# A streaming encoder layer: feed-forward three steps behind its block, weight conversions spread over three steps

## The diff under test

- The feed-forward of block n-3 is the fill of step n, from step 4 on; steps 1 to 3 have none. The tail does the feed-forwards of the sample block and of blocks 6, 7 and 8, and the transposes for them.
- A block's residual is stored to the output in HBM after its output projection and loaded again for its feed-forward (a ring of six tiles, as before).
- Modulation and conversions of output weights are spread over steps 0, 1 and 2; the pieces move to step 4. Three staging buffers for loads instead of four, four for stores instead of two.
- The gate g2 is multiplied onto the product of the second feed-forward matmul; one copy of w_ffn_out is stored instead of two, each scaled. The sample's copy of the scaled w_out stays in SBUF.
- The converted input weights are written where block 0 reads them, and stored to HBM from there by four large DMAs.
- Vectors come as rows and are transposed by one matmul; the rotary tables are scaled step by step on POOL instead of being stored to HBM and reloaded.

```diff
--- before.py
+++ after.py
+LAG = 3
...
+SB = again(0, 33)
+TAIL = [again(n, 34 + 4 * i) for i, n in enumerate(range(10 - LAG, NBLK))]
+FORDER = BL[1:9 - LAG] + [SB, BL[9 - LAG]] + TAIL
+PF = LAG + 1
...
-        self.X = BL[n + 1] if n + 1 < NBLK else SB if n + 1 == NBLK else None
-        passes = [BL[n - 1]] if 2 <= n < NBLK else [SB, BL[8]] if n == NBLK else []
-        self.b0 = len(USE)
+        self.X = [BL[n + 1]] if n + 1 < NBLK else [SB] if n + 1 == NBLK else TAIL
+        self.P = BL[n - LAG] if n > LAG else None
+        self.b0, self.o0 = len(USE), COUNT["o"]
         self.segs, self.total = [], 0
-        for kind, B in [(k, B) for B in passes for k in "GO"] + ([("X", self.X)] if self.X else []):
+        if n < NBLK:
+            order = ([("G", self.P), ("O", self.P)] if self.P else []) + [("X", self.X[0])]
+        else:
+            order = [("G", SB), ("O", SB)]
+            for i, B in enumerate([self.P] + TAIL):
+                order += [("G", B)] + [("X", B2) for B2 in TAIL[i:i + 1]] + [("O", B)]
...
+XSEQ = []
+for _n in range(NBLK):
+    XSEQ += [("x", BL[_n], _t) for _t in range(BL[_n].NT)]
+    if _n >= LAG:
+        XSEQ += [("f", BL[_n + 1 - LAG], _t) for _t in range(4)]
+XSEQ += [("f", B, _t) for B in [SB] + TAIL for _t in range(B.NT)]
+XI = {(k, B.n, t): i for i, (k, B, t) in enumerate(XSEQ)}
...
+BG_STEP = [[("ukv", 0)] + _ada(0) + _ada(1) + [("in", k) for k in range(8)] + [("uq", 0), ("uq", 1)],
+           _ada(2) + [("out", k) for k in range(4)],
+           _ada(3) + [("fo", k) for k in range(8)],
+           _ada(4) + _ada(5) + [("fo", k) for k in range(8, 11)]]
+BG = sum(BG_STEP, [])
...
-NSF = 4
+NSF = 3
+NSO = 4
...
+            at = (n - 1, (k, 1 + 3 * k, 1 + 3 * k, 1 + 4 * k)[n])
+            out.append((ada, conv, (b, before), list(st), at))
...
-    s_tab = dram("s_tab", [SEQ + DEC, 128], "Internal")
-    s_wout = [dram(f"s_wout{v}", [128, 8192], "Internal", BF16) for v in range(2)]
+    s_g = dram("s_g", [2, D], "Internal")
+    s_wout = dram("s_wout", [128, 8192], "Internal", BF16)
     s_ffn_in = dram("s_ffn_in", [NJ * 128, 2048], "Internal", BF16)
-    s_ffn_out = [dram(f"s_ffn_out{v}", [2 * NJ * 128, 512], "Internal", BF16) for v in range(2)]
+    s_ffn_out = dram("s_ffn_out", [2 * NJ * 128, 512], "Internal", BF16)
...
+        if n == 0 and name in ("wu", "wv", "wq"):
+            return i % NMR * MSLOT, S["v_bg"], BGP[BGI[("in", 7)]][1]
+        if n == 0 and name in ("woa", "wob"):
+            return i % NMR * MSLOT, S["v_bg"], BGP[BGI[("out", 3)]][1]
...
-            elif kind == "in":
-                ld(s_win_u.d(k * 128, (4096, 128), (1024, 4), (1, 128)), so(b, 0, (128, 4), (1, 128)), BST[b])
-                ld(s_win_v.d(k * 512, (4096, 128), (1, 512)), so(b, 512, (1, 512)), BST[b])
-                ld(s_win_q.d(k * 384, (3072, 128), (1, 384)), so(b, 1024, (1, 384)), BST[b])
-                ld(s_win_kv.d(k * 288, (2304, 128), (1, 288)), so(b, 1408, (1, 288)), BST[b])
             elif kind == "uq":
                 ld(s_wuq.d(k * 1536, (2304, 128), (1, 768 * (2 - k))), so(b, 0, (1, 768 * (2 - k))), BST[b])
             elif kind == "out":
-                for v in range(2):
-                    ld(s_wout[v].d(k * 2048, (8192, 128), (1, 2048)), so(v, 0, (1, 2048)), BST[v])
+                ld(s_wout.d(k * 2048, (8192, 128), (1, 2048)), so(b, 0, (1, 2048)), BST[b])
             elif kind == "fo":
-                for v in range(2):
-                    for half in range(2):
-                        ld(s_ffn_out[v].d((half * NJ + 2 * k) * 128 * 512, (512, 128), (128 * 512, 2), (1, 512)), so(v, half * 512, (1024, 2), (1, 512)), BST[v])
+                for half in range(2):
+                    ld(s_ffn_out.d((half * NJ + 2 * k) * 128 * 512, (512, 128), (128 * 512, 2), (1, 512)), so(b, half * 512, (1024, 2), (1, 512)), BST[b])
+            if (kind, k) == ("in", 7):
+                for dst, w, src in ((s_win_u, 4096, MR(0, 128, 0, (1, 4096))), (s_win_v, 4096, MR(0, 128, MSLOT, (1, 4096))),
+                                    (s_win_q, 3072, MR(0, 128, 2 * MSLOT, (1, 3072))), (s_win_kv, 2304, GTb(0, 128, 0, (1, 2304)))):
+                    ld(dst.d(0, (w, 128), (1, w)), src, S["st_v"])
+            if (kind, k) == ("fo", 1):
+                q.wait_ge(S["a_gbc"], 8)
+                ld(s_g.d(0, (2048, 1), (1, 2048)), GT(0, 1, 0, (1, 2048)), S["st_v"])
...
+        def x_load(i):
+            kind, B, t = XSEQ[i]
+            o, sem, _ = xb_at(kind, B, t)
+            if i >= NXB:
+                q.wait_ge(S["sty%d" % (i % NXB)], 16 * (i // NXB))
+            if kind == "f":
+                spilled(B, t)
+            src = (y_s if B.s else y_p) if kind == "f" else x_s if B.s else x_p
+            ld(XB(0, B.rows, o, (1, D)), src.d((B.t0 + t * B.rows) * D, (D, B.rows), (1, D)), sem)
+
+        def spilled(B, t):
+            i = XI[("x", B.n, t)]
+            q.wait_ge(S["sty%d" % (i % NXB)], 16 * (i // NXB + 1))
+
+        def x_store(i):
+
+            kind, B, t = XSEQ[i]
+            o, _, _ = xb_at(kind, B, t)
+            if kind == "x":
+                q.wait_ge(S["v_wo"], 2 * (B.c4 + t + 1))
+            else:
+                q.wait_ge(S["v_O"], SEG[("O", B.c4)][1].o0 + B.NT + t + 1)
             dst = y_s if B.s else y_p
-            ld(dst.d((B.t0 + t * B.rows) * D, (D, B.rows), (1, D)), XB(0, B.rows, xb_at(idx), (1, D)), S["sty%d" % (idx % NXB)])
+            ld(dst.d((B.t0 + t * B.rows) * D, (D, B.rows), (1, D)), XB(0, B.rows, o, (1, D)), S["sty%d" % (i % NXB)])
...
+        def gate_load(B):
+
+            _, g = SEG[("G", B.c4)]
+            q.wait_ge(S["p_F"], g.b0 + 2 * NJ)
+            q.wait_ge(S["st_v"], 96)
+            ld(h_of(B)[1](0, 128, 0, (1, D)), s_g.d(B.v * D, (0, 128), (1, D)), S["ldc"])
...
+        for src, r0, r in ((n1g, 0, 8), (n2g, 8, 8), (qng, 16, 3), (kvg, 19, 2), (c2, 21, 16)):
+            ld(RS(r0, r, 1536, (1, 128)), src.d(0, (128, r), (1, 128)), S["ld_vec"])
...
-                ins = e.tensor_copy(out=so(b, 0, (1, 1696)), in_=sf(l, 0, (1, 1696)))
+                e.tensor_copy(out=MR(0, 128, k * 128, (1024, 4), (1, 128)), in_=sf(l, 0, (128, 4), (1, 128)))
+                e.tensor_copy(out=MR(0, 128, MSLOT + k * 512, (1, 512)), in_=sf(l, 512, (1, 512)))
+                e.tensor_copy(out=MR(0, 128, 2 * MSLOT + k * 384, (1, 384)), in_=sf(l, 1024, (1, 384)))
+                ins = e.tensor_copy(out=GTb(0, 128, k * 288, (1, 288)), in_=sf(l, 1408, (1, 288)))
             elif kind == "uq":
                 for c in range(2 - k):
                     for io, w, oo in ((0, 64, 0), (64, 32, 512)):
                         ins = e.tensor_scalar(out=so(b, c * 768 + oo, (w, 8), (1, w)), in0=sf(l, c * 768 + io, (96, 8), (1, w)),
                                               scalar1=CF(0, 128, C_QNG + 2 * k + c, (1, 1)), scalar2=None, op0=ALU.mult)
+            elif kind == "out":
+                q.wait_ge(S["a_gbc"], 4)
+                e.tensor_tensor(out=so(b, 0, (1024, 2), (1, 1024)), in0=sf(l, 0, (1024, 2), (1, 1024)), in1=GT(0, 128, 0, (0, 2), (1, 1024)), op=ALU.mult)
+                q.wait_ge(S["st_v"], 64)
+                q.wait_ge(*((S["p_A"], 2) if k < 2 else (S["p_C"], 2)))
+                at, _, _ = mr_at(0, "woa" if k < 2 else "wob")
+                ins = e.tensor_tensor(out=MR(0, 128, at + (k % 2) * 2048, (1024, 2), (1, 1024)), in0=sf(l, 0, (1024, 2), (1, 1024)),
+                                      in1=GT(0, 128, 1024, (0, 2), (1, 1024)), op=ALU.mult)
             else:
-                q.wait_ge(S["a_gbc"], 4 if kind == "out" else 8)
-                for v in range(2):
-                    ins = e.tensor_tensor(out=so(v, 0, (1024, 2), (1, 1024)), in0=sf(l, 0, (1024, 2), (1, 1024)),
-                                          in1=GT(0, 128, v * 1024, (0, 2), (1, 1024)), op=ALU.mult)
+                ins = e.tensor_copy(out=so(b, 0, (1, 2048)), in_=sf(l, 0, (1, 2048)))
...
-                        xr = XB(0, fb.rows, xb_at(fb.c4 + tt) + half * 512, (1, 512))
-                        if fb.s:
-                            q.wait_ge(S["ldx3"], 16 * 6)
+                        at, sem, v = xb_at("f", fb, tt)
+                        xr = XB(0, fb.rows, at + half * 512, (1, 512))
+                        q.wait_ge(sem, v)
+                        q.wait_ge(S["ldc"], 16 * (N_LDC + FORDER.index(fb) + 1))
+                        q.wait_ge(S["v_F"], g.v0)
+                        q.wait_ge(S["v_O"], g.o0 + i)
                         q.wait_ge(S["p_F"], b + 1)
-                        e.tensor_tensor(out=xr, in0=PS[F.bank(b)](0, fb.rows, 0, (1, 512)), in1=xr, op=ALU.add).then_inc(S["v_F"], 1)
+                        e.tensor_tensor(out=TG(0, fb.rows, 0, (1, 512)), in0=PS[F.bank(b)](0, fb.rows, 0, (1, 512)),
+                                        in1=h_of(fb)[1](0, fb.rows, half * 512, (1, 512)), op=ALU.mult).then_inc(S["v_F"], 1)
+                        q.wait_ge(S["v_F"], g.v0 + i + 1)
```

(132 more changed lines are left out.)

457 lines of the change are left out of this document (227 added, 230 removed).

## The computation

```python
def trunk_layer(x, c, pos, past, w):          # x: 4096 prompt rows, or 64 sample rows with a cache of 2048
    sh1, sc1, g1, sh2, sc2, g2 = ada_modulation(c, w['w_ada'], w['b_ada'])      # silu(c) @ w_ada, six parts of 1024
    h = rmsnorm(x, w['norm1_g']) * (1.0 + sc1) + sh1
    u, v, c_q, c_kv, k_r = jnp.split(h @ w['w_in'], IN_SPLITS, axis=-1)         # 512, 512, 384, 256, 32 columns
    y_a = gmlp_mix(gelu(u), gelu(v), w['w_s'], w['b_s'])
    q, ckv, krope = ...                       # 8 heads of 64 + 32 columns, normalised, rotary
    y_b = attention(...)                      # causal by chunks of 64
    x = x + g1 * (jnp.concatenate([y_a, y_b], axis=-1) @ w['w_out'])
    h2 = rmsnorm(x, w['norm2_g']) * (1.0 + sc2) + sh2
    gate, up = jnp.split(h2 @ w['w_ffn_in'], 2, axis=-1)                        # 1024 -> 2 x 2816
    return x + g2 * ((jax.nn.silu(gate) * up) @ w['w_ffn_out'])                 # 2816 -> 1024
```

## Baseline

| what | value |
|---|---|
| time, 3 runs | 2604.42 us (median; 2596.27 to 2828.32) |
| the profiled execution: own time, span of its slowest core | 2591.55 us, 2590.0 us |
| busy: TensorE, VectorE (DVE), ScalarE (ACT), GpSimd (POOL) | 2135.4 (82%), 1012.2 (39%), 1102.1 (43%), 451.5 (17%) |
| TensorE busy, 0 to 175 us; 175 to 305 us | 76.83 us; 75.63 us |
| scaled conversion of output weights, DVE L1634 | 30 times, 2322 ns, 68.4 us |
| output tile of a feed-forward added to its residual, DVE L1697 | 66 times, 690 ns, 45.6 us |
| HBM read, written | 360.41 MB, 70.71 MB |

### Its profile

One profiled execution on the slowest core, in us unless ns is written; L12 is line 12 of the kernel. 1 busy time (PEld: TensorE's weight loads), 2 busy tenths in 40 slices (PEclk: granted clock), 3 DMA queues, 4 the chain that ended last, 5 costly groups with the idle time before them and its releaser, 6 DMA issues.

```text
span 2590.0 us, 35562 instructions; the slowest of 8 cores (2562.3 to 2590.0 us)
## 1 busy us (share of the span) xinstructions
PE 2135.4 (82%) x11023; PEld 1006.9 (39%) x11023; DVE 1012.2 (39%) x1413; ACT 1102.1 (43%) x1648; POOL 451.5 (17%) x752
## 2 busy tenths in 40 slices
PE   3645642786698899899899989999999989999799
PEld 0212221243243444444444444444444445444444
DVE  1323155535353543444353435332443225322332
ACT  1322211333333354355445544556346654676210
POOL 4421043015000500240042004200240005000000
PEclk9766765898798999999999999999999999999899
DMA  6997767769967466555746563646555464345753
GB/s 190 243 280 202 251 197 222 152 184 267 243 167 202 156 142 155 153 158 139 183 132 179 126 159 133 178 102 165 152 164 124 111 169 140 104 105 139 223 209 126
DMA packets 286747, 442.07 MB, mean 171 GB/s; under 512 B 47967, under 2 KB 211487, under 8 KB 281958
## 3 DMA queue, kind: packets, MB, share of 16 engines
q1 hardware_dynamic: 286566, 439.80, 61.8%
HBM read 360.41 MB, written 70.71 MB: 166 GB/s over the span
## 4 chain that ended last, share of the span: by engine, by line
PE 62%; DMA 13%; issue 8%; DVE 6%; SPq 4%; ACT 4%; POOL 2%; DVEq 0%; ACTq 0%; POOLq 0%
PE ps L1112 18%; PE ps L1125 11%; PE ps L1312 8%; PE ps L1301 8%; SPq L541 4%; DMA RS<-RS 3%; DMA FR<-w_ffn_in 2%; PE ps L1169 2%; PE ps L1160 2%; PE ps L1347 2%; DVE SO L1634 2%; ACT RS L1550 1%; PE ps L1200 1%; DMA s_ffn_out<-SO 1%; PE ps L1351 1%
## 5 line engine op out<-in xcount | busy, mean ns | idle before, releaser
L1550 ACT ACTIVATE RS<-ps 128x1024 bf16<-128x1024 f32 (+2 forms) x600 | 570.8, 959 | 401.6 <-PE ps L1301 389.6
L1112 PE MATMUL ps<-H,FR 128*128 128x512 bf16 x2816 | 691.1, 385 | 27.2 <-DVE TG L1684 25.4
L1112 PEld LDWEIGHTS ps<-H,FR 128*128 128x128 bf16 x2816 | 271.7, 99 | 343.4 <-issue 59.8
L1312 PE MATMUL ps<-RS,VT 128*65 128x512 bf16 (+4 forms) x1288 | 336.7, 350 | 55.0 <-ACT RS L1565 47.1
L1125 PE MATMUL ps<-FR,AT 128*128 128x512 bf16 x1408 | 345.8, 379 | 1.5 <-DMA FR<-s_ffn_out 1.4
L1790 DVE RECIPROCAL RS<-RS 1x256 f32<-1x256 f32 (+1 forms) x144 | 223.6, 1573 | 273.5 <-ACT RS L1565 272.0
L894 POOL TENSOR_SCALAR SM<-SM 128x1 f32<-128x1 f32 (+3 forms) x132 | 33.5, 254 | 1574.8 <-ACT XN L1409 868.4
L1301 PE MATMUL ps<-QT,KR 96*128 96x512 bf16 (+1 forms) x1024 | 276.6, 361 | 28.5 <-ACT RS L1550 19.2
L1312 PEld LDWEIGHTS ps<-RS,VT 128*65 128x65 bf16 (+1 forms) x1288 | 129.0, 114 | 182.5 <-issue 80.9
L1125 PEld LDWEIGHTS ps<-FR,AT 128*128 128x128 bf16 x1408 | 135.2, 97 | 159.8 <-issue 5.8
L896 POOL TENSOR_TENSOR SM<-SM,CF 128x1 f32<-128x1 f32 (+3 forms) x132 | 190.3, 1442 | 19.6 <-POOL SM L894 0.2
(11 more groups left out here) (160 smaller groups left out, 2106.8 us busy)
## 6 DMA issues: line engine op xcount, KB each, us to landing
FR<-s_ffn_in SPq DMA_DIRECT2D x176, 512.0 KB, 4.8
FR<-s_ffn_out SPq DMA_DIRECT2D x396, 128.0 KB, 3.2
SF<-w_ada SPq DMA_DIRECT2D x24, 1024.0 KB, 10.4
FR<-w_ffn_in SPq DMA_DIRECT2D x44, 512.0 KB, 7.1
KR<-s_k SPq DMA_DIRECT2D x112, 192.0 KB, 4.6
MR<-s_wout SPq DMA_DIRECT2D x18, 1024.0 KB, 6.7
XE<-x_p SPq DMA_DIRECT2D x32, 512.0 KB, 6.0
XB<-x_p SPq DMA_DIRECT2D x32, 512.0 KB, 6.0
```

The lines of the kernel that those rows point to most:

```text
L1112: ins = e.matmul(PS[F.bank(b)](0, 128, 0, (1, fb.NQ)), lhsT=FR(0, 128, u * 512 + kc * 256 + part * 128, (1, 128)), rhs=h2_of(fb, kc), star ...
L1312: ins = e.matmul(PS[4](0, 65, c0, (1, NQ - c0)), lhsT=VT(0, rk, vo, (1, 65)), rhs=RSb(0, rk, pb + col + c0, (1, NQ - c0)), start=(w == 0 a ...
L1550: e.activation(out=RSb(0, rk, pb + off, *dims), in_=PS[2 * (u % 2)](0, rk, off, *dims), func=AF.Exp, scale=SCALE).then_inc(S["a_exp"], 1)
```

## A guess before measuring

It took TensorE to bound the kernel from about 840 us, with most idle time before that. Sum: 2590 - 65 - 380 + 260 + 25 + 45 = 2475, the timed median some 10 us higher: 2480 us, between 2405 and 2560.

## Timing with the edit

The kernel now needs 5.8% more time.

The changed kernel takes 2775.12 us in the median (2751.66 to 2955.81, 4 runs), the kernel before 2607.34 us beside it. The ratio is 1.0583, with a 95% interval of 1.0507 to 1.0659: slower by 5.8%. The median of the changed kernel holds executions in which one die ran at a lower clock; the ratio doesn't.

The account below looks back on a forecast made before the run.

Parts of the forecast that it names:

- Its one way to be slower: Steps 1 to 3 held by DMA and projection latencies (570 us, not 405), first 305 us gaining nothing: about 2700 us; slower 0.07.
- The failed step: Steps 1, 2 and 3 without fill: some 120, 135 and 150 us, together 405 instead of 785, so -380.
- the 30 us of latency: Step 3 without fill: 30 us added to 250 - 130 for latencies that the fill hid, giving 150 us.
- The first 305 us: Start of the kernel: 65 us less, from removed scaled weight copies, store ping-pong, HBM round trip and rope tables.
- The two feed-forwards in the tail: End of the kernel: two feed-forwards moved from steps 2 and 3, 130 us each, +260 us.
- Step 4 with the conversions: Step 4 inherits the input weights' conversions, spread over 64 units of attention instead of 32: +25 us.
- The residual's store and reload: Each block's added 2 MB store and load, claimed with the gate's multiplication to be mostly off the path.
- The 45 us that the prediction added for DMA and for a lower clock: Early steps: same external weights in less time and a lower clock of a less busy TensorE, +45 us.

## Afterwards

### Why the prediction was wrong

The prediction was 2480 us (2405 to 2560), faster by over 2% with a chance of 0.8. Measured: 2775.12 us in the median, ratio 1.0583. Its one way to be slower, some 2700 us with steps 1 to 3 taking 570 us in all, is nearly what happened to these steps (550 us); slower in all got a chance of 0.07.

**The main cause.** The change takes two feed-forwards out of steps 2 and 3 (the attention blocks in which they filled TensorE's waits) and puts them into the tail, behind the last block. There they cost their full time: the tail grew from 169.4 to 424.6 us, 128 us for each. In step 3 the feed-forward had stood in time that TensorE would spend waiting anyway, so taking it out freed only 48 us (233.1 to 184.7). Step 2 gave 97 (280.1 to 182.8), but some 65 of these are conversions of weights that moved to step 4 and came back there. So the move costs some 175 us net by the traces, while the whole grew by 160: the first stage and step 1 gave back 91, and the steps from 4 on took 77 more besides. The direct test: the same number of matmuls put back into the unfilled step 3, computing nothing of use and without a feed-forward's loads and its work on ScalarE and VectorE, made the kernel only 30 us slower. And with the real feed-forward back in step 3 (two steps behind its block instead of three) the kernel was 46 us faster: the tail gave back 123 us, and steps 3 and 4 took 84 more in the mean of the cores. No run puts both feed-forwards back, so how much of the 5.8% would go with them is shown by this sum only.

**The failed step: "without a fill step 3 should take 250 - 130, and 30 more for latencies that the fill now hides: 150 us; step 2 some 135, step 1 some 120".** They took 185, 183 and 183: 550 us instead of 405. The mechanism was named and its size set by guess; the 30 us of latency were 65 in step 3 by the prediction's own 250 - 130, and 80 by the 233.1 us that the filled step really took, less 128. The projections of a filled step took 86.8 us with TensorE busy 81.6; without their 170 fill matmuls they take 83.3. In their second half each tile's chain over ScalarE, VectorE and GpSimd takes 8.95 us, and with the fill the same place took 10.0 us a tile in the mean. Attention is paced by the normalisation of a head, 10.6 us for the reciprocal, a DMA that spreads it over 64 partitions, and the multiplication; without that DMA and its waits in steps 1 to 3 the kernel was 61 us faster, and attention with what follows it in step 3 went from 101.4 to 74.3 us. The kernel before had that chain as well (the same reciprocal, and the DMA RS<-RS in its chain of waits), but with 358 fill matmuls beside its 48 units a head of step 3 lasted 15.4 us (123.2 / 8), longer than the chain. Step 1 never had a feed-forward: its conversions were thinned out, which took it from 232.5 to 182.7 us and not to 120, and its projections, with what is left of them, still take 98.6.

**The other terms.**

- The first 305 us: 65 us foreseen, 41 measured. All lie before step 0; step 0 itself stayed at 132 us.
- The two feed-forwards in the tail: 260 foreseen, 255 measured. Right; 1,056 matmuls alone come to 259, so the added multiplication by the gate shows no price there.
- Step 4 with the conversions: 25 foreseen, 80 measured. "Spreads them over 64 units" was wrong where it mattered. 14 of the 22 conversions stand in the projections of step 4, as 13 of 22 did in step 2 before, since 170 of the 352 matmuls that need them stand there, however many units follow. These projections took 137.9 us; those of step 2 of the kernel before took 121.5, and with the residual's two waits taken out the changed kernel has 121 to 128. Less the 12 to 15 us that every later step's projections grew by, some 65 of the 80 us are the price of the conversions (an estimate); before, it stood in step 2.
- The residual's store and reload, "mostly off the path": they were on the path at the start of each step from 4 on. A reload can't be issued before the store that frees its buffer has landed, 11 us; ScalarE's gelu and, in SyncE's queue, the next weights stand behind it. Steps 5 to 8 grew by 62 us. With both waits out (the norm reading tiles that need no late reload, and the weights issued ahead of the store), their projections took 7 us less each and step 4 as much less; with only the norm's wait out, nothing was gained (ratio 1.0582). The rest of the 62 us, 4 to 7 us in each step's projections and up to 10 us of attention in steps 5 and 8, stays open.
- The 45 us that the prediction added for DMA and for a lower clock: not separable. In the unfilled step 3 the granted clock was 0.80, where the filled one had 0.96 in the projections and 1.00 in attention, but raising it to 0.94 with the added matmuls didn't shorten the projections, and it rose to 0.93 in attention by itself when the DMA of the normalisation was taken out.

By terms: 24 (start) + 145 (unfilled steps) + 55 (step 4) + 62 (steps 5 to 8) - 5 (tail) - 45 (the allowance) leaves 236 of the 275 us between the predicted sum of 2475 and the span of 2750. The other 40 are a mistake of the sum: the prediction started the three steps at 305 us and ended them at 1090, where step 4 of the kernel before begins at 1050.7. It credited 785 us to steps that took 745.7.

In SyncE's queue the store is issued at 1138.72 us, the reload, which waits for its landing, at 1149.63, and the weights behind them only at 1152.85: one long wait held back what was issued after it. The Trainium skill's page "DMA: Bandwidth & Descriptors" states in "Anatomy of one DMA — SWDGE (gpsimd) path" that DMA engines don't wait on semaphores and that any such wait happens on the issuing sequencer before dispatch. This trace, of transfers issued by SyncE, agrees.

### What to carry to other kernels

Work that fills the time in which its engine waits for others costs much less than its own time, and moved to a dense stretch it costs all of it (here 48 us and 128): before moving a filler, ask what the stage takes without it, by finding its longest chain per tile and per head, and not by subtracting the filler's busy time. An idle engine early in a kernel calls for more filler there or a shorter chain, and deferring work takes the filler away. A buffer that is stored and reloaded needs a free slot of its own, or the landing of the store stands at the head of an in-order queue; when such a wait goes, look at what stands behind it in every queue before counting the gain.

### What the runs showed of the hardware

- The granted clock was lower where TensorE waited more (each figure is a mean over a stretch in which the clock changes between its two levels, full and half). In step 3 without its fill it was 0.79 in projections and attention; with 528 more matmuls 0.94 and 0.99; without the DMA of the normalisation 0.93 in attention with no more matmuls at all (186 in either window). Over the whole, TensorE's busy time for equal work grew from 2135.4 to 2200.7 us while the mean clock of these cores fell from 0.915 to 0.893; busy time times clock is nearly the same, 1954 and 1965.
- Spreading one row of 2 KB over 64 partitions (128 KB, SBUF to SBUF) took 6.3 to 6.4 us from issue to landing, about as long as a load of 512 KB from HBM (medians of 4.9 to 8.0 us by tensor). The fit of the Trainium skill ("DMA: Bandwidth & Descriptors", "Anatomy of one DMA — SWDGE (gpsimd) path"), 2.0 us + bytes / 436e3, gives an estimate of 2.3 us for it; it was measured on transfers that GpSimd issues, these are SyncE's, and the measured number decides.
- A 512 KB store of a tile to the output in HBM (residuals and results alike, 64 of them) landed after 8.9 us in the median, the reload of a residual after 4.9.
